# Two-layer flow block on one core: early modulation of layer 1, first two expert blocks put together on chip, tables by wide operations

### What does this kernel compute?

```python
for l in range(DEPTH):                       # DEPTH = 2
    sh1, sc1, ga1, sh2, sc2, ga2 = adaln(c, w_mod[l], b_mod[l])       # silu(c) @ w_mod + b_mod
    csh1, csc1, cga1, csh2, csc2, cga2 = adaln(c_ctx, w_mod[l], b_mod[l])
    cols_c = split_columns(modulate(rms_norm(ctx, g_norm1[l]), csh1, csc1) @ w_in[l])
    cols_x = split_columns(modulate(rms_norm(x, g_norm1[l]), sh1, sc1) @ w_in[l])
    ...                                      # gated linear attention, two convolutions, pooling
    x = x + ga1 * (jnp.concatenate([y_gla_x, y_loc_x], axis=-1) @ w_out[l])
    ...                                      # the same for ctx, unless last
    m_x = modulate(rms_norm(x, g_norm2[l]), sh2, sc2)
    y = hier_moe(concatenate([m_x, m_c]), ...)      # top-1 of 4 groups, top-2 of its 8 experts
    x = x + ga2 * y[:n_lat]
return rms_norm(x, g_final)

# an expert: (silu(gt) * up) @ w_out[e],  gt, up = split(h[toks] @ w_in[e], 2)
```

### What does the change do?

The diff does four things. (1) Layer 1's mods 0 to 3 ("next") are computed in layer 0: their four chunks are loaded behind layer 0's mod 11 in slots 0 and 3, the products run in the scan of layer 0 (two after tile 2, two after the last "out"), and the expert chunks that had these slots early come later. Layer 1's stream then begins with `w_in`. (2) The order of the scan: "pre" of tile 0 and "o" of tile 0 come before mods 10 and 11, both `w_out` chunks are loaded before them, and "pre" of tile t lies between the transposes and "out" of tile t - 1. (3) The tokens of the first two blocks of each layer are put together by one-hot products with the rows that are on chip, not gathered from HBM. (4) The one-hot terms of the tables are made by a few wide operations in place of 4 or 8 narrow ones each; slots and weights come from one product of 128 columns in place of two of 64.

```diff
 # gla_steps
-    steps = [("scores", 0), ("scores", 1), ("mod", 10), ("mod", 11), ("pre", 0, 0), ("pre", 0, 1), ("o", 0), ("modT", 5)]
+    last = nt - 1
+    steps = [("scores", 0), ("scores", 1), ("pre", 0, 0), ("pre", 0, 1), ("o", 0), ("mod", 10), ("mod", 11)]
     for t in range(1, nt):
         if t + 1 < nt:
             steps.append(("scores", t + 1))
-        steps += [("o", t), ("ty", t - 1), ("out", t - 1, 0), ("out", t - 1, 1), ("pre", t, 0), ("pre", t, 1)]
-    return steps + [("ty", nt - 1), ("out", nt - 1, 0), ("out", nt - 1, 1)]
+        steps.append(("o", t))
+        if t == 1:
+            steps.append(("modT", 5))
+        if t == 3:
+            steps.append(("nextT", 0))
+        steps += [("ty", t - 1), ("pre", t, 0)]
+        if t == last:
+            steps.append(("ty", t))
+        steps += [("pre", t, 1), ("out", t - 1, 0), ("out", t - 1, 1)]
+        if t == 2:
+            steps += [("next", 0), ("next", 1)]
+    steps += [("out", last, 0), ("out", last, 1)]
+    if l + 1 < DEPTH:
+        steps += [("next", 2), ("next", 3), ("nextT", 1)]
+    return steps
...
 # stream
-    first = [(l, "mod", n) for n in range(4)] + [(l, "win", n) for n in (0, 1, 2, 4, 3)]
-    return first + [(l, "mod", n) for n in range(4, 10)] + [(l, "wout", 0), (l, "mod", 10), (l, "wout", 1), (l, "mod", 11)]
+    keys = [(l, "mod", n) for n in range(4)] if l == 0 else []
+    keys += [(l, "win", n) for n in (0, 1, 2, 4, 3)] + [(l, "mod", n) for n in range(4, 10)]
+    keys += [(l, "wout", 0), (l, "wout", 1), (l, "mod", 10), (l, "mod", 11)]
+    if l + 1 < DEPTH:
+        keys += [(l + 1, "mod", n) for n in range(4)]
+    return keys
+
+def stream_slots(l):
+    slots = [0, 1, 2, 3] if l == 0 else []
+    slots += [0, 1, 2, 3, 0] + [1, 2, 1, 2, 3, 1] + [2, 1, 0, 3]
+    if l + 1 < DEPTH:
+        slots += [0, 3, 0, 3]
+    return slots
-STREAM_SLOTS = [0, 1, 2, 3, 0, 1, 2, 3, 0, 1, 2, 1, 2, 3, 1, 2, 0, 1, 3]
...
 # route
+            for j in range(2):
+                ins = tt(mine[j][:, 0:nt, :], bc(const("block"), 1, nt), bc(pos[:, j, 0:nt], 2, MAX_BLOCKS), ALU.is_equal)
+            link(ins)
+            tt(first[:, 0:nt, :], mine[0][:, 0:nt, :], mine[1][:, 0:nt, :], ALU.add).then_inc(s_first, 1)
...
             for j in range(2):
-                for t in range(nt):
-                    i = j * nt + t
-                    ts(oneh[:, i, :], const("slot"), place[:, j, t:t + 1], None, ALU.is_equal)
-                    ts(rtok[:, i, :], const("block"), blk[:, j, t:t + 1], const("tok1")[:, t:t + 1], ALU.is_equal,
-                       ALU.mult).then_inc(s_oneh, 1)
+                n = slice(j * nt, (j + 1) * nt)
+                tt(inblk[:, n, :], bc(const("block"), 1, nt), bc(blk[:, j, 0:nt], 2, MAX_BLOCKS), ALU.is_equal)
+                ins = tt(oneh[:, n, :], bc(const("slot"), 1, nt), bc(place[:, j, 0:nt], 2, P), ALU.is_equal)
+            link(ins)
...
 # SP, the expert chunks ahead of the loop
-                for e, c in ((0, 0), (2, 0), (0, 1), (0, 2), (2, 1), (2, 2), (1, 0), (1, 1), (1, 2)):
+                early = ((0, 1), (0, 0)) if l + 1 < DEPTH else ((0, 0), (2, 0), (0, 1))
+                for e, c in early + ((0, 2),) + ((2, 0),) * (l + 1 < DEPTH) + ((2, 1), (2, 2), (1, 0), (1, 1), (1, 2)):
...
 # ACT
+                act.wait_ge(s_pool, xg_clear[l])
+                for b in range(2):
+                    bank = take(act, l, "first", b)
+                    copy(xg[:, b, :], bank[:, 0:QTR]).then_inc(s_xg, 1)
...
 # PE
-                bank = open_(l, "slots")
+                got(pe, "A", l, "htok", nt - 1, 1)
+                pe.wait_ge(s_first, l + 1)
+                for b in range(2):
+                    bank = open_(l, "first", b)
+                    for t in range(nt):
+                        for g in range(4):
+                            ins = mm(bank[BLK * g:BLK * (g + 1), 0:QTR], first[:, t, BLK * b:BLK * (b + 1)],
+                                     htok[:, t, QTR * g:QTR * (g + 1)], start=t == 0, stop=t == nt - 1)
+                    ins.then_inc(made, 1)
+                pe.wait_ge(s_oneh, l + 1)
+                bank = open_(l, "tables")
                 for i in range(2 * nt):
-                    pe.wait_ge(s_oneh, 2 * sum(LAYER_T[:l]) + i + 1)
-                    ins = mm(bank[:, 0:MAX_BLOCKS], oneh[:, i, :], rtok[:, i, :], start=i == 0, stop=i == 2 * nt - 1)
+                    ins = mm(bank[:, 0:P], oneh[:, i, :], rows2[:, i, :, :].rearrange("p w b -> p (w b)"), start=i == 0,
+                             stop=i == 2 * nt - 1)
...
+                pe.wait_ge(s_xg, 2 * l + 2)
...
 # POOL
-                pool.wait_ge(s_tab, l + 1)
-                pool.wait_ge(s_hd, 16 * sum(LAYER_T[:l + 1]))
-                for b in range(2):
-                    gather(b, b)
...
+                for b in range(2):
+                    pool.wait_ge(s_xg, 2 * l + b + 1)
+                    turn(b, b)
```

More of the change, by code:

```diff
@@ new lines, in gla_steps, with turned_jobs, scan_jobs @@
+        if t == 2:
[4 more added lines that the diff above has]
+    return steps
+def turned_jobs(name, i):
+    return [((name, i, 0), "D"), ((name, i, 1), "D")]
+def scan_jobs(l, opened):
+    readers = {"mod": "A", "next": "A", "o": "AD", "ty": "A", "out": "D", "pre": "D"}
+    jobs = []
+    for name, *args in gla_steps(l):
+        if name == "scores":
+            jobs += [(("score", args[0], 0), "D"), (("score", args[0], 1), "D")]
+        elif name in ("modT", "nextT"):
+            jobs += turned_jobs(name, args[0])
+        elif name == "pre" and opened:
+            jobs.append((("out", *args), "D"))
+        elif name != "pre" and not (name == "out" and opened):
+            jobs.append(((name, *args), readers[name]))
+    return jobs
@@ L164, in psum_jobs @@
+def psum_jobs(l, opened=False):
+    nt = layer_tiles(l)
+    jobs = []
+    if l == 0:
+        for i in range(2):
+            jobs += [(("mod", 2 * i), "A"), (("mod", 2 * i + 1), "A")] + turned_jobs("modT", i)
+    jobs += [(("vec",), "D")]
     jobs += [(("norm", 0, k), "AD"[k % 2]) for k in range(KT)]
@@ L172, in psum_jobs @@
     jobs += [(("mod", 4), "A"), (("mod", 5), "A")]
-    jobs += [(("cum", i), "A") for i in range(4)] + [(("dec",), "A")] + mod_jobs(2)
+    jobs += [(("cum", i), "A") for i in range(4)] + [(("dec",), "A")] + turned_jobs("modT", 2)
     jobs += [(("qkv", 0), "A"), (("pm", 0), "D"), (("pm", 1), "D"), (("qkv", 1), "A")]
-    jobs += [(("mod", 6), "A"), (("mod", 7), "A"), (("qkv", 2), "A")] + mod_jobs(3) + [(("qkv", 3), "A")]
+    jobs += [(("mod", 6), "A"), (("mod", 7), "A"), (("qkv", 2), "A")] + turned_jobs("modT", 3) + [(("qkv", 3), "A")]
     jobs += [(("mod", 8), "A"), (("mod", 9), "A")]
-    jobs += [(("tq", 0), "A"), (("tk", 0), "A")] + mod_jobs(4) + [(("tq", 1), "A"), (("tk", 1), "A")]
+    jobs += [(("tq", 0), "A"), (("tk", 0), "A")] + turned_jobs("modT", 4) + [(("tq", 1), "A"), (("tk", 1), "A")]
     jobs += [(("kv", t, par), "D") for t in (2, 3, 0, 1) for par in range(2)]
[L179 to L186, removed]
+    jobs += scan_jobs(l, opened)
     jobs += [(("norm", 1, k), "AD"[k % 2]) for k in range(KT)]
@@ L189, in psum_jobs @@
     jobs += [(("htok", t, h), "A") for t in range(nt) for h in range(2)]
-    jobs += [(("cnt",), "D"), (("pos",), "D"), (("blocks",), "D"), (("slots",), "D"), (("weights",), "D")]
+    jobs += [(("cnt",), "D"), (("pos",), "D"), (("blocks",), "D"), (("first", 0), ""), (("first", 1), ""), (("tables",), "D")]
     return [((l,) + k, c) for k, c in jobs]
@@ L283, in build @@
         bmod = sb("bmod", [P, 6, KT])
+        bnext = sb("bnext", [P, 2, KT])
+        gnext = sb("gnext", [P, KT])
         modv = sb("modv", [P, 2, 2, 2, KT])
@@ L378, in build @@
         lgT = work[:, 3072:3584]
+        mine = [lgT[:, 256 * j:256 * (j + 1)].rearrange("p (t s) -> p t s", t=TILES) for j in range(2)]
+        first = work[:, 2048:2304].rearrange("p (t s) -> p t s", t=TILES)
+        inblk = work[:, 3584:4096].rearrange("p (n b) -> p n b", b=MAX_BLOCKS)
         oneh = work[:, 4096:5120].rearrange("p (n s) -> p n s", s=P)
-        rtok = work[:, 5120:5632].rearrange("p (n b) -> p n b", b=MAX_BLOCKS)
-        rwt = work[:, 5632:6144].rearrange("p (n b) -> p n b", b=MAX_BLOCKS)
+        rows2 = work[:, 5120:6144].rearrange("p (n w b) -> p n w b", w=2, b=MAX_BLOCKS)
         made, read_a, read_d = sem("made"), sem("read_a"), sem("read_d")
@@ L436, in build @@
         jobs = PsumJobs([j for l in range(DEPTH) for j in psum_jobs(l)])
-        jobs.lay_out([k for l in range(DEPTH) for k in opening_order(l)])
+        jobs.lay_out([k for l in range(DEPTH) for k, _ in psum_jobs(l, opened=True)])
         chunks = Ring()
         for l in range(DEPTH):
-            for n, key in enumerate(stream(l)):
-                chunks.add(key, STREAM_SLOTS[n])
+            for key, at in zip(stream(l), stream_slots(l)):
+                chunks.add(key, at)
             for e in range(NE):
@@ L559, in route @@
```

(128 more changed lines are left out.)

36 lines of the change are left out of this document (18 added, 18 removed).

### What does the profiler show before the change?

How to read it: one execution, slowest core, us unless ns; L and a number is a source line. 1 busy time by engine, 2 the same in 40 slices (tenths; PEclk the granted TensorE clock), 3 DMA queues, 4 the chain that set the end, 5 groups by cost and what they waited for, 6 DMA issues and landing times.

```text
span 1539.6 us, 31687 instructions
## 1 busy us (share of the span) xinstructions
PE 1231.7 (80%) x12778; PEld 668.1 (43%) x12779; DVE 578.8 (38%) x1319; ACT 206.3 (13%) x428; POOL 203.0 (13%) x356
## 2 busy tenths in 40 slices
PE   3999988769999999767996899876888766566664
PEld 1545444355555554334553775443444333233332
DVE  0292144246777777445774431432111110110102
ACT  3103210230000000000001342130000000000001
POOL 0004011011111111011110020112111110111100
PEclk9999999969999999989998999996999988877887
DMA  9521770287999889999999647656999999999995
GB/s 331 207 81 60 268 273 35 106 317 278 412 422 416 355 335 423 417 421 418 420 417 388 223 139 284 253 231 234 417 399 393 415 423 419 419 421 418 422 418 216
DMA packets 101339, 498.29 MB, mean 324 GB/s; under 512 B 10641, under 2 KB 13441, under 8 KB 84789
## 3 DMA queue, kind: packets, MB, share of 16 engines
q1 hardware_dynamic: 93588, 483.55, 78.3%
q0 software_dynamic: 5088, 8.32, 1.5%
q10 hardware_dynamic: 2624, 5.88, 1.0%
HBM read 499.24 MB, written 4.23 MB: 327 GB/s over the span
## 4 chain that ended last, share of the span: by engine, by line
PE 52%; SPq 17%; DMA 17%; DVE 6%; ACT 4%; issue 4%; DVEq 0%; POOL 0%; ACTq 0%; POOLq 0%
SPq L699 16%; PE bank L1398 13%; PE bank L1154 8%; PE bank L1423 7%; DMA ring<-in_expert_w_in 6%; PE bank L1305 6%; PE bank L1413 5%; DMA ring<-in_w_mod 5%; DMA work<-in_expert_w_out 4%; PE bank L1228 3%; DVE resid L1520 2%; PE bank L1109 2%; ACT msb L892 2%; PE bank L1404 2%; PE bank L1128 1%
## 5 line engine op out<-in xcount | busy, mean ns | idle before, releaser
L1398 PE MATMUL bank<-ring,msb 128*32 128x256 f32 x3520 | 237.4, 415 | 80.6 <-DMA ring<-in_expert_w_in 59.8
L1520 DVE TENSOR_TENSOR resid<-bank,resid 128x512 f32<-128x512 f32 x384 | 238.2, 683 | 120.0 <-PE bank L1423 120.0
L892 ACT ACTIVATE msb<-bank 128x256 f32<-128x256 f32 (+1 forms) x194 | 70.3, 363 | 981.4 <-PE bank L1398 859.3
L1398 PEld LDWEIGHTS bank<-ring,msb 128*32 128x32 f32 x3520 | 113.1, 117 | 193.7 <-DMA ring<-in_expert_w_in 76.5
L1757 DVE COPY msb<-bank 128x256 f32<-128x256 f32 x87 | 36.5, 420 | 307.3 <-PE bank L1388 307.2
L1413 PE MATMUL bank<-ring,msb 128*32 128x256 f32 x1760 | 116.8, 410 | 39.2 <-DMA ring<-in_expert_w_out 31.9
L872 POOL COPY work<-work 128x256 f32<-128x256 f32 x88 | 35.1, 398 | 704.7 <-issue 359.7
L1154 PE MATMUL bank<-actT,ring 128*128 128x512 f32 (+1 forms) x384 | 124.2, 486 | 0.0
L1423 PE MATMUL bank<-work 32*128 32x256 f32 x1408 | 112.7, 438 | 5.4 <-DVE msb L1776 4.5
L851 POOL DMA_INDIRECT work<-h_rows,gidx x92 | 93.9, 1020 | 78.4 <-POOL gidx L848 75.8
L1154 PEld LDWEIGHTS bank<-actT,ring 128*128 128x128 f32 x384 | 72.9, 190 | 50.3 <-issue 45.2
(11 more groups left out here) (198 smaller groups left out, 1091.9 us busy)
## 6 DMA issues: line engine op xcount, KB each, us to landing
ring<-in_expert_w_in SPq DMA_DIRECT2D x84, 2048.0 KB, 28.7
ring<-in_expert_w_out SPq DMA_DIRECT2D x42, 2048.0 KB, 33.9
ring<-in_w_mod SPq DMA_DIRECT2D x24, 2048.0 KB, 11.0
actT<-in_expert_w_in SPq DMA_DIRECT2D x22, 2048.0 KB, 25.6
states<-in_expert_w_in SPq DMA_DIRECT2D x22, 2048.0 KB, 30.2
work<-in_expert_w_out SPq DMA_DIRECT2D x22, 2048.0 KB, 32.1
ring<-in_w_in SPq DMA_DIRECT2D x8, 2048.0 KB, 10.4
ring<-in_w_out SPq DMA_DIRECT2D x4, 2048.0 KB, 13.3
```

The source lines that it names most:

```text
L892: return act.activation(o, i, func, **kw)
L1398: ins = mm(PS[1][q, 0:256], xeT[:, c % 2, BLK * (c // 2):BLK * (c // 2 + 1)], w[:, k, 256 * g:256 * (g + 1)], start=c == 0, stop=c == KT - 1)
L1520: ins = tt(v, PS[4 + g].rearrange("p (t n) -> p t n", t=2), v, ALU.add)
```

### How fast was the old version?

| what | value |
|---|---|
| time, median of 3 runs (lowest, highest) | 1548.31 us (1546.06, 1548.96) |
| profiled execution: its own time, its span | 1541.42 us, 1539.6 us |
| TensorE (PE) busy | 1231.7 us (80%) |
| VectorE (DVE), ScalarE (ACT), GpSimd (POOL) busy | 578.8, 206.3, 203.0 us |
| HBM read over the span | 499.24 MB, 327 GB/s |
| DMA share in 250-300, 300-350, 350-400 us | 0.11, 0.82, 0.80 |
| DMA share in 400-600, 600-800 us | 0.95, 1.01 |
| DMA share in 850-900, 1000-1050 us | 0.53, 0.64 |
| PE idle before the transposes of layer 0's second norm (308.73 us) | 7.51 us |

### What was expected?

The two expert phases, paced by the weight stream, fill most of the span, so their earlier starts count: 13 + 5 + 6 = 24 us, 27 with the interleaved "pre", giving 1521 us, between 1506 and 1537.

### Faster or slower?

The kernel now needs 3.0% less time.

The changed kernel takes 1500.28 us (median of four runs, 1497.81 to 1500.66) against 1547.18 us of the kernel before in four runs: a ratio of 0.9695, 95% interval 0.9676 to 0.9715, or about 47 us less. That is faster than the forecast range, whose lower end was 1506. From the page of after: the span, TensorE's line, and in 40 slices the granted clock and the DMA share in tenths.

What follows compares the result with a forecast made beforehand.

Steps and rivals of the forecast that it cites:

- between the layers: From layer 0's last residual addition to layer 1's input projection: without four mod products and copies, projection about 13 us earlier.
- the routing: Before each layer's first expert block: without the gather it begins earlier, 6 us in layer 1 and 4 in layer 0.
- nothing for layer 0: Layer 0's net: experts start some 1 us earlier, two chunks fewer are loaded ahead, so counted as zero.
- The wait for mods 10 and 11: In each mixer: "pre" ahead covers part of TensorE's wait but now waits for the second output chunk; 5 us per layer.
- The interleaving: In the scan: "pre" interleaved with the tiles gives a few us more, taking the sum from 24 to 27.
- Layer 0's payment: Early mods in layer 0: two products take 3.6 us, two pairs with transposes and copies about 8, partly in a hole.
- The slower way: Layer 0's stream moves its expert end by 20 us, gather gives nothing, layer change only 12: 1556 us; slower 0.05.

### Why was the forecast wrong?

The forecast was 1521 us, a gain of 27: 13 between the layers, 5 in each mixer for mods 10 and 11, 10 for the routing (the sum as written took 6 of these, layer 1's), a few for the interleaved "pre", and nothing for layer 0, whose experts it held to start 1 us earlier at most. It had the direction and the mechanisms; the measured gain is 47 us.

**The step that failed** is that nothing for layer 0. Its experts start 10.9 us earlier (345.1 us before, 334.2 after). From the end of layer 0's experts to the start of layer 1's the kernel gained 28.4 us more, where the forecast had its whole 27, and the expert phases gave 2.2: together the 41.5 us between the profiled executions. The nothing came of a term that was too small, the order of the scan: 5 us per layer and a few.

**The main cause of the outcome is that order.** Put alone into the kernel before, it took the time from 1544.2 to 1513.8 us (ratio 0.9801, 0.9768 to 0.9833), some 30 of the 47 us. The stage from the last qkv product to the router's logits fell from 126.3 to 108.7 us in layer 0 and from 76.5 to 65.6 in layer 1: 28.5 us, where the forecast had 5 us per layer and about 3 for the interleaving. Of the 28.5 us, 18.8 are idle time of TensorE that is gone, and 9.7 are the same matmuls done in less busy time, at a higher granted clock.

**The wait for mods 10 and 11** was said to come back only partly, as "pre" would now wait for the second output chunk. It doesn't: in the changed kernel "pre" starts right behind the scores at 209.88 us of layer 0, and TensorE's row shows no idle piece before it. With "pre" of the later tiles put behind "out" again, so that little more than this part of the order was left, layer 1's stage still took 66.4 us, 10.1 less than before. So the term was 10 us in layer 1, not 5. The 11.6 us that the forecast read as the wait is the chain's time on the load; TensorE stood idle for 5.38 us of it. What came back on top lies behind the wait: mod 11's product took 3.38 us where that of mod 10 took 1.93, and the next 32 products of the output projection 15.70 us in place of 14.00.

**The interleaving** was "a few more". Undoing it alone in the changed kernel cost 9.2 us in all, 9.3 in layer 0's scan and 0.4 in layer 1's. Layer 0 has four tiles, and in the kernel before "out" waited at three of them 1.4 to 2.6 us for transposed rows; twice the eight products that followed took 5.40 us in place of 3.70. With the interleaving undone such waits are back: between 200 and 290 us TensorE is idle for 5.0 us, 0.3 in the changed kernel, and the granted clock is 0.77 and 0.89 in two windows of 10 us, 1.00 in all of them in the changed kernel. Over layer 0's stage the same 527 matmuls took 113.7 us of busy time with it undone and 109.6 in the changed kernel, so some 4.1 of the 9.3 us are slower products and 5.2 are idle time. Of the clock the Trainium skill ("TensorE: Matmul & The Clock Gate", Part 1, "What's actually happening") says that "the default state is throttled, and activity releases the throttle"; the trace agrees in so far as two of the three waits were followed by 5.40 us for eight products, and it does not show why the third was followed by 3.70.

**Layer 0's payment** was about right in size and wrong in its sum. The early mods cost 6.9 us in the scan and 1.3 in the routing (the changed kernel with and without them); the forecast counted 3.6 us and a part of 8. But it set this against a gain of 5 in the mixer and 4 in the routing. The order alone gave 17.6 in that mixer.

**Between the layers** 13 us were expected and 12.1 came. **The routing** was expected to give 4 us in layer 0 and 6 in layer 1, and gave 2.7 and 7.0. The cause was right, the way past the gather, but the wide operations were no part of it: the gather table is ready 20.5 us after layer 0's logits, 16.2 before. With the first blocks gathered again and the wide tables kept, the kernel took 21.6 us more. In layer 0 the gather then began when the last store of `h` had landed, 15.4 us after its issue (9.2 in the kernel before) and 1.9 us after its table was ready.

**The slower way** that the forecast named was layer 0's weight stream, with two chunks more to load later. It didn't come: layer 0's expert phase took 488.6 us, 489.5 before. Both phases kept their length in every variant (487.8 to 490.3, 479.1 to 482.1), so that an earlier start came out at the end undiminished, as the forecast had it.

### What carries over to other kernels?

Size a wait on TensorE by the rows behind it too: what it does next at the lower clock costs as well (9.7 us here, beside 18.8 us of idle time), and work that is ready, moved into the gap, gives back both. Where products alternate between ready work and work that waits for another engine's rows, put the ready work between the request and its use in every tile; here it brought 9.3 us in the layer of four tiles and 0.4 in that of two. A wide operation that joins two tables makes both wait for the later one, so look at which of them the next step needs first, and at what that step waits for last: here the gather waited for a store and not for its table.

### What did the runs show of the hardware?

An idle gap alone did not tell which rate followed: after 2.60 us of idle time the eight products took 5.40 us, after 2.54 us at the next tile 3.70, and after 1.37 us at the third 5.40. With the interleaving undone, a gap of 2.54 us, the same length, was followed by 6.73 us. What the engine did ahead of these gaps differed too, and no run varied it by itself.

The store of `h` beside a fuller weight stream took longer. The answers on that tile give, over all stores and gathers, before and after:

```profile
DMA to landing us min/median/max: 2.1/6.7/11.3
```

```profile
DMA to landing us min/median/max: 2.7/6.8/15.8
```

The longest, a store each time, was 11.3 us before, in layer 1, and 15.8 after, the last store of layer 0. The variants tell what goes with it. That last store of layer 0 landed 15.8, 15.4 and 15.4 us after its issue in the three kernels with the early mods (the changed one, the one with the first blocks gathered, the one with "pre" behind "out"), and 9.2, 9.6 and 10.2 in the three without (the kernel before, the order alone, the changed kernel without early mods). In the window of 10 us of its issue and the one after, the DMA share was 0.97 to 1.04 in the first three and 0.60 to 0.84 in the others. In the Trainium skill ("DMA: Bandwidth & Descriptors", on queues, rings and completion order) each DMA engine serves the queues that have work in turn; the longer landing beside the fuller weight stream agrees with that, though no run here shows the order in which an engine served them.
